# The last four residual blocks of a two-layer decoder step: other buffers, another order, another queue

**Profile.** How to read it: one execution, slowest core, us unless ns; L and a number is a source line. 1 busy time by engine, 2 the same in 40 slices (tenths; PEclk the granted TensorE clock), 3 DMA queues, 4 the chain that set the end, 5 groups by cost and what they waited for, 6 DMA issues and landing times.

```text
span 498.5 us, 8290 instructions; the slowest of 8 cores (494.2 to 498.5 us)
## 1 busy us (share of the span) xinstructions
PE 414.7 (83%) x2270; PEld 195.8 (39%) x2312; DVE 393.6 (79%) x501; ACT 308.0 (62%) x452; POOL 249.7 (50%) x305
## 2 busy tenths in 40 slices
PE   1657479598888888788889999989999999999990
PEld 1323133243334343343334445445444455444440
DVE  1868948999999999999979866867887775787555
ACT  4478688999888988889875233425725434433322
POOL 0456758867777777445657521324543641232121
PEclk9998687999999999999999999989999999999995
DMA  7999999997873344322335535522313322322175
GB/s 222 260 170 235 188 201 184 174 188 94 198 190 128 126 128 129 120 75 103 98 113 149 148 128 135 199 85 85 125 49 107 92 75 85 107 84 87 68 265 201
DMA packets 30868, 69.77 MB, mean 140 GB/s; under 512 B 2435, under 2 KB 15747, under 8 KB 30806
## 3 DMA queue, kind: packets, MB, share of 16 engines
q1 hardware_dynamic: 19350, 57.17, 36.5%
q0 software_dynamic: 11472, 12.06, 18.2%
HBM read 63.64 MB, written 18.36 MB: 164 GB/s over the span
## 4 chain that ended last, share of the span: by engine, by line
PE 39%; DVE 17%; DMA 12%; issue 12%; ACT 10%; POOL 7%; SPq 1%; DVEq 0%; ACTq 0%; POOLq 0%; another core or an unknown queue 0%
PE PA L301 10%; PE PO L469 10%; PE PG L301 8%; DMA W_in<-a_w_in 7%; DMA HG<-a_w_in 3%; DVE WK L733 3%; ACT L553 3%; PE PR L327 3%; POOL HG L1084 3%; DVE WK L759 3%; DMA XR<-x_p 2%; PE PO L276 2%; DVE XR L772 2%; DVE HG L819 2%; DVE ST L766 2%
## 5 line engine op out<-in xcount | busy, mean ns | idle before, releaser
L301 PE MATMUL PG<-UT,W_in 128*128 128x512 bf16 x504 | 123.2, 393 | 7.7 <-DMA W_in<-a_w_in 7.0
L301 PE MATMUL PA<-UT,W_in 128*128 128x512 bf16 x498 | 117.1, 385 | 2.5 <-DVE UT L717 1.6
L469 PE MATMUL PO<-W_out,HG 128*128 128x512 bf16 x450 | 103.6, 379 | 5.5 <-POOL HG L1084 4.3
L733 DVE SCALAR_TENSOR_TENSOR WK<-PA,VT,WK 128x511 f32<-128x511 f32 (+2 forms) x96 | 71.6, 746 | 10.8 <-ACT WK L535 3.8
L301 PEld LDWEIGHTS PG<-UT,W_in 128*128 128x128 bf16 x512 | 50.6, 100 | 69.6 <-issue 15.3
L544 ACT ACTIVATE WK<-PG 128x1024 f32<-128x1024 f32 x32 | 32.8, 1024 | 66.8 <-PE PG L301 66.8
L301 PEld LDWEIGHTS PA<-UT,W_in 128*128 128x128 bf16 x512 | 49.6, 99 | 57.5 <-issue 5.1
L469 PEld LDWEIGHTS PO<-W_out,HG 128*128 128x128 bf16 x464 | 44.7, 98 | 61.5 <-issue 9.1
L1116 POOL COPY ST<-EXT 128x15 f32<-128x15 f32 x32 | 12.1, 380 | 100.4 <-ACT EXT L575 100.4
L717 DVE TENSOR_TENSOR UT<-PO,VT 128x1024 bf16<-128x1024 bf16 x30 | 36.4, 1212 | 28.1 <-PE PO L276 28.1
L1084 POOL TENSOR_TENSOR HG<-WK 128x1024 bf16<-128x1024 f32 x16 | 37.7, 2355 | 30.8 <-DVE WK L759 30.8
(11 more groups left out here) (174 smaller groups left out, 642.7 us busy)
## 6 DMA issues: line engine op xcount, KB each, us to landing
XR<-x_p SPq DMA_DIRECT2D x34, 512.0 KB, 6.2
XN<-x_p SPq DMA_DIRECT2D x30, 512.0 KB, 6.0
x_p<-XR SPq DMA_DIRECT2D x16, 512.0 KB, 3.3
y_p<-XR SPq DMA_DIRECT2D x16, 512.0 KB, 2.8
W_in<-b_w_in POOLq DMA_DIRECT2D x4, 1024.0 KB, 20.4
W_in<-a_w_in POOLq DMA_DIRECT2D x2, 1024.0 KB, 28.1
W_out<-a_w_out POOLq DMA_DIRECT2D x2, 1024.0 KB, 36.5
W_out<-b_w_out POOLq DMA_DIRECT2D x2, 1024.0 KB, 16.4
```

Of the source, the lines that this page charges most:

```text
L301: last = e.matmul((PG if half else PA)[:, ci, :], lhsT=W_in[l][:, k, m * 128:(m + 1) * 128], rhs=ut[:, k, :], start=(k == 0), stop=(k == N ...
L469: last = e.matmul(bank[:, half, :], lhsT=hg[:, k, s * 128:(s + 1) * 128], rhs=W_out[l][:, k, half * 512:(half + 1) * 512], start=(k == 0), ...
L733: e.scalar_tensor_tensor(out=xc, in0=PA[:, ci, 0:T - d], scalar=vcol(c, V_CW0 + k), in1=xc, op0=ALU.mult, op1=ALU.add).then_inc(dve_conv, 1)
```

**Timings so far.**

| | before |
|---|---|
| time, median of 3 runs | 499.38 us (499.07 to 499.86) |
| profiled execution, its time | 500.06 us |
| its spans, cores 0 to 7 | 498.5, 494.2, 495.5, 496.8, 497.0, 495.2, 497.1, 495.7 us |
| granted TensorE clock | 0.966 to 0.971 |
| TensorE / VectorE / ScalarE / GpSimd busy (core 0) | 83% / 79% / 62% / 50% |

**Reference program.**

```python
u = rmsnorm(x, g); xb, gate = split(u @ w_in)      # both layers
# layer 0: causal conv of 4 taps, RG-LRU scan
y = (hs * silu(gate)) @ w_out;  x1 = x + y
# layer 1: pooled means over windows 2, 4, 8, 16, minus xb; grouped projection z
y = (z * silu(gate)) @ w_out;   x2 = x1 + y
y_prompt = rmsnorm(x2, final_norm)
# also returned: the last 3 pre-conv rows, the last LRU state, the last 15 pre-pool rows
```

**Change tried.** Blocks 28 and 29 use `XN[0]` and `XN[1]` as residual buffers, whose last reader, block 31 of the input, is done by then; they are loaded in stages 28 and 29. Blocks 30 and 31 use `XR[0]` and `XR[1]`, so they wait for the stores of blocks 24 and 25. TensorE runs block 31's projection straight after block 30's, ahead of the states' transposes. ScalarE and VectorE copy the states' rows later, after `final_square(31)` and `final(30)`, and ScalarE's queue issues the three stores of those rows. Nothing else differs in what is computed.

```diff
+        HOME = [XR[o % 4] for o in range(28)] + [XN[0], XN[1], XR[0], XR[1]]
+        def home(o):
+            return o % 4 if o < 28 else (4, 5, 0, 1)[o - 28]
+        def use(o):
+            return o // 4 + 1 if o < 28 else (1, 1, 8, 8)[o - 28]
 ...
# pe
-            for o in range(2 * NP - LAG, NB - 1):
+            for o in range(2 * NP - LAG, NB):
                 out(o)
             sample(2 * NP)
-            out(NB - 1)
# act
                     samp_leave(2, 19, PA)
+                    e.wait_ge(dve_s, 55)
+                    e.wait_ge(act_s, 14)
+                    e.dma_start(out=o_conv_p, in_=STG[2][0:3, :]).then_inc(st_row[2], 16)
+                    e.dma_start(out=o_lru_p, in_=STG[2][3:4, :]).then_inc(st_row[2], 16)
+                    e.dma_start(out=o_pool_p, in_=STG[2][4:19, :]).then_inc(st_row[2], 16)
 ...
             for o in range(2 * NP - LAG, NB):
-                if o == NB - 1:
-                    sample(2 * NP + 1)
                 final_square(o)
+            sample(2 * NP + 1)
# dve
             for o in range(2 * NP - LAG + 1, NB):
-                if o == NB - 1:
-                    sample(2 * NP + 1)
                 residual(o)
                 final(o - 1)
+            sample(2 * NP + 1)
             final(NB - 1)
# sp
-                    e.wait_ge(st_xr[o % 4], 16 * (o // 4))
+                    if use(o) > 1:
+                        e.wait_ge(st_xr[home(o)], 16 * (use(o) - 1))
+                    else:
+                        e.wait_ge(pool_xs, o - 1)
 ...
                 sample(t)
-            store(2 * NP - LAG - 2)
-            load_xr(2 * NP - LAG + 1)
-            store(2 * NP - LAG - 1)
-            load_xr(2 * NP - LAG + 2)
+                if t in (28, 29):
+                    load_xr(t)
+            store(25)
+            load_xr(30)
+            store(26)
+            load_xr(31)
             sample(2 * NP)
-            store(2 * NP - LAG)
-            load_xr(2 * NP - LAG + 3)
-            store(2 * NP - LAG + 1)
-            load_xr(2 * NP - LAG + 4)
-            store(2 * NP - LAG + 2)
-            sample(2 * NP + 1)
-            store(2 * NP - LAG + 3)
-            store(2 * NP - LAG + 4)
+            for o in range(27, NB):
+                store(o)
```

More of the change, by code:

```diff
@@ L169, in build_program @@
         ld_xn = [sem("ld_xn%d" % s) for s in range(2)]
-        ld_xr = [sem("ld_xr%d" % s) for s in range(4)]
-        st_xr = [sem("st_xr%d" % s) for s in range(4)]
+        ld_xr = [sem("ld_xr%d" % s) for s in range(6)]
+        st_xr = [sem("st_xr%d" % s) for s in range(6)]
         ld_vecs = sem("ld_vecs")
@@ L597, in final_square @@
                 e.wait_ge(dve_res, o + 1)
-                e.activation(out=A2M[:, 0, :].bitcast(BF16), in_=XR[o % 4][:, :], func=AF.Square,
+                e.activation(out=A2M[:, 0, :].bitcast(BF16), in_=HOME[o][:, :], func=AF.Square,
                              accum_out=SS[:, 4 + f % 4:5 + f % 4]).then_inc(act_fsq, 1)
@@ L768, in residual @@
             def residual(o):
-                bank, xr = OUT_BANKS[o], XR[o % 4][:, :].rearrange("p (h d) -> p h d", h=2)
+                bank, xr = OUT_BANKS[o], HOME[o][:, :].rearrange("p (h d) -> p h d", h=2)
                 e.wait_ge(pe_out, o + 1)
-                e.wait_ge(ld_xr[o % 4], 16 * (o // 4 + 1))
+                e.wait_ge(ld_xr[home(o)], 16 * use(o))
                 e.tensor_tensor(out=xr, in0=bank[:, :, :], in1=xr, op=ALU.add).then_inc(dve_res, 1)
@@ L775, in final @@
                 f = o - NP
-                x = XR[o % 4][:, :]
+                x = HOME[o][:, :]
                 if f == 0:
@@ L1231, in load_xr @@
                 else:
-                    e.wait_ge(st_xr[o % 4], 16 * (o // 4))
-                e.dma_start(out=XR[o % 4][:], in_=rows(x_p if o < NP else x1_p, o % NP)).then_inc(ld_xr[o % 4], 16)
+                    if use(o) > 1:
+                        e.wait_ge(st_xr[home(o)], 16 * (use(o) - 1))
+                    else:
+                        e.wait_ge(pool_xs, o - 1)
+                e.dma_start(out=HOME[o][:], in_=rows(x_p if o < NP else x1_p, o % NP)).then_inc(ld_xr[home(o)], 16)
             def store(o):
@@ L1239, in store @@
                     e.wait_ge(dve_fin, o - NP + 1)
-                e.dma_start(out=rows(x1_p if o < NP else y_p, o % NP), in_=XR[o % 4][:]).then_inc(st_xr[o % 4], 16)
+                e.dma_start(out=rows(x1_p if o < NP else y_p, o % NP), in_=HOME[o][:]).then_inc(st_xr[home(o)], 16)
             def sample(t):
@@ L1273, in sample @@
                         e.dma_start(out=y_s[:, st, :], in_=XSR[st * 16:(st + 1) * 16, :]).then_inc(st_ys, 16)
[L1274 to L1279, removed]
             e.dma_start(out=XN0[0][:], in_=rows(x_p, 0)).then_inc(ld_xn0[0], 16)
@@ L1304, in sp @@
                 sample(t)
-            store(2 * NP - LAG - 2)
-            load_xr(2 * NP - LAG + 1)
-            store(2 * NP - LAG - 1)
-            load_xr(2 * NP - LAG + 2)
-            sample(2 * NP)
-            store(2 * NP - LAG)
-            load_xr(2 * NP - LAG + 3)
-            store(2 * NP - LAG + 1)
-            load_xr(2 * NP - LAG + 4)
-            store(2 * NP - LAG + 2)
-            sample(2 * NP + 1)
-            store(2 * NP - LAG + 3)
-            store(2 * NP - LAG + 4)
-            for r in range(4):
-                e.wait_ge(st_xr[r], 16 * (NB // 4))
+                if t in (28, 29):
[4 more added lines that the diff above has]
+            load_xr(31)
+            sample(2 * NP)
+            for o in range(27, NB):
+                store(o)
+            for r in range(6):
+                e.wait_ge(st_xr[r], 16 * (8, 8, 7, 7, 1, 1)[r])
             e.wait_ge(st_old, 16)
```

**Effect.** Change in run time: -0.97%.

The changed kernel takes 494.36 us (median of 4 runs, 493.70 to 494.83), beside 499.23 us for the kernel before on the same chip. The ratio is 0.9903, 95% interval 0.9885 to 0.9922: 4.9 us less. Ratios here leave disturbed runs out, medians do not.

A forecast was written before the change was run, and what follows sets the result against it. Behind the last stage the prediction took buffers, not TensorE, as the bound; block 31's add starting at its projection's end gains 5.4 us in core 0, so median 499.38 less some 5.2 gives 494.2 us, range 492.9 to 496.2.

The forecast's parts named there:

- the tail was bound by its loads: Behind the last stage, late residual rows, not TensorE, set the end; with the loads out of the chain, TensorE would.
- block 30's rows had waited for block 26's store: Core 0, before: block 30's rows, loaded only from 481.40 and 5.94 us on the way, had waited for that store.
- 5.4 us in core 0 and 4.3 us in core 1: Block 31's add would start at its projection's end: 484.93 instead of 490.37 in core 0; the same step in core 1.
- the sum: Forecast total: median 499.38 less some 5.2 us gives 494.2 us; core 0 would end at 493.1, core 6 at 492.8.
- The 0.88 us: On TensorE in core 0, block 31's projection takes the transposes' place at 481.31 and ends 0.88 us earlier, at 484.93.
- The 3.6 us from the last add to the last scaling: Core 0, block 31's add to last scaling: 3.6 us, set by squares and inverse root, would be kept.
- The danger named: Early loads delay other transfers in stages 28 and 29 by 5.94 us, stages wait: about 500.1 us; slower, chance 0.03.
- the slowest core's gain counts nearly whole: Core 0, slowest by 1.4 us, gains 5.4 us, which counts nearly whole against cores that give back less.
- 5.2 us for 5.4: Some 5.2 us was taken off the median 499.38, where core 0's own gain was put at 5.4 us.
- The 4.3 us that it lent core 6: Core 1's gain of 4.3 us, applied to core 6: 497.1 - 4.3 = 492.8 us.

**Why the prediction was right.**

The main cause of the 4.9 us is that the last residual rows no longer come late: their buffers are free earlier, and their loads leave SyncE's queue earlier: block 30's 1.4 us after the start of block 28's projection (core 2), where before it was 10.4 (core 0). With the new buffers and the earlier loads alone, and every order and queue as before, the kernel took 494.55 us, ratio 0.9908 to the kernel before; with the other order on TensorE and the other queue alone it took 499.63 us, ratio 1.0005. The whole change took 494.36 us, ratio 0.9903.

- That the tail was bound by its loads and would then be bound by TensorE: right. Before, block 30's add in core 0 ended an idle time of 3.74 us when its load landed; after, the same add and block 31's wait for TensorE in core 2, 1.03 us each. The loads of blocks 30 and 31 went out at 471.61 and 474.73 and were needed at 480.87 and 484.32.
- That block 30's rows had waited for block 26's store: wrong in the wait, though not in the gain. In core 0 that store had landed at 479.9, 1.5 us before the load left at 481.40. The load left right behind block 27's store, ahead of it in SyncE's queue, and so it did in all eight cores, 0.45 us behind it, with block 26's store landed 0.7 to 2.2 us before. In core 0 block 27's store was late because block 28's rows were: VectorE added them, after a wait of 3.05 us, before it scaled block 27. So the early load of block 28 cuts this chain too; how much of the gain comes from the two new buffers and how much from the two old ones that blocks 30 and 31 now use wasn't separated.
- The size of it, 5.4 us in core 0 and 4.3 us in core 1: right, some 0.2 us too large. From the start of block 28's projection to block 31's add it was 19.41 us in core 0 and 18.32 in core 1 before, and 14.15 in every core after: 5.3 and 4.2 us. The add starts 0.17 us behind the modelled end of the projection (484.32 against 480.53 + 3.62 = 484.15), which the sum had left out.
- The 0.88 us for moving the projection ahead of the transposes: measured as 15.02 - 14.15 = 0.87 us between the kernel with the buffers alone and the whole change. The sum took it as a part of the whole, and rightly: alone, in a tail bound by loads, the order gave nothing that the times show (499.63 us). What the sum didn't show is that this part also needs the other queue: with the new buffers and order, but the states' rows stored by SyncE, the mean tail from block 28's projection to the end was 23.3 us, beside 23.4 with the new buffers alone and 22.6 with everything.
- The 3.6 us from the last add to the last scaling were kept: 487.94 - 484.32 = 3.62.
- What the sum missed: from the start of the last scaling to the end it took 498.5 - 493.96 = 4.5 us in core 0 before and 4.8 in core 2 after. The last store isn't the reason: from issue to landing it took 2.66 and 2.65 us. From its landing to the end it took 0.54 us in every core before and 0.74 in every core after, and so it did in the other kernels: 0.54 with four residual buffers, 0.74 with six. SyncE ends by waiting for each buffer's stores in turn and then for five other counts; with six buffers in place of four, and the last store in the second of them, nine waits stand behind that landing in place of five, and in the trace they are 0.05 us apart.
- The danger named, that the two early loads would hold up stages 28 and 29: it didn't come. They were issued at 428.29 and 437.13 in core 2. From 430 to 450 us the share of busy DMA engines in core 2 rose from 0.22 to 0.56, and TensorE was busy for 19.50 us of these 20 before and 20.00 after.
- That the slowest core's gain counts nearly whole: right in size. The prediction took 5.2 us for 5.4 without a row for the difference, and by luck that covers about half of what the sum had too much, 0.2 us in the start of the add and 0.2 at the end. The 4.3 us that it lent core 6 from core 1 was too small: core 6 gained 19.34 - 14.15 = 5.2 us up to block 31's add. The tail, from the start of block 28's projection to the end of the span, of the slowest core went from 27.5 us (core 0) to 22.5 (core 2); its other 0.8 us in the profiled spans, 498.5 to 492.7, lie ahead of the tail, where block 28's projection began at 470.96 and at 470.17. In one and the same execution of the whole change that start already differs by more from core to core (467.90 to 470.17), so these 0.8 us are not put down to the change.

The Trainium skill, "DMA: Bandwidth & Descriptors", section "Issuing engines are not separate DMA queues", says that issuing transfers from several engines saves only the sequencer's time of issuing them, usually small beside the transfer. For the issues alone the trace agrees: the three of the states' rows take about 1.2 us on ScalarE's queue (0.54, 0.32 and 0.33), where the last block's store takes 2.65. But with the rows on SyncE the store of block 30 went out 1.8 us after it was ready, 0.7 us waiting for the states' copy and 1.1 us behind the three issues, and the end came 0.7 us later: what the second queue saved was also the wait in front of those issues.

**What to carry to other kernels.**

In a tail where loads reuse the buffers of stores, look for what has gone idle elsewhere: with two dead input buffers the last loads left the chain, and only then did the order of the matmuls count, with 0.87 us in the trace, too little for the times to show. To learn what holds a load, look at when its buffer's store landed and also at what stands ahead of it in its queue: here the two were 1.5 us apart. Putting a load ahead of the store that frees its neighbour, in one queue that runs in order, can hold up the very store that the next load needs: it cost 0.4% here. A small transfer that waits for a late copy belongs in a queue where no big store stands behind it.

**What was not expected of the hardware.**

- Moving each of the last four loads one place ahead in SyncE's queue made the kernel slower, ratio 1.0037 (1.0018 to 1.0055): a store whose data were ready at 476.61 was issued at 482.26, because the load in front of it waited for another store, which took 5.82 us, and four small stores stood between them.
- The tail differed between the cores by 1.3 us while it hung on transfers (26.2 to 27.5 us) and by 0.2 us once it hung on TensorE (22.5 to 22.7 us), and the time from the start of block 28's projection to block 31's add became the same, 14.15 us, in all eight.
- Waits that were long met still cost time at the end of SyncE's program: with four more of them behind the last store's landing, the time from that landing to the end went from 0.54 to 0.74 us in every core.
